# A mixture-of-experts stage on one Trainium2 core: token numbers loaded a block ahead, and the last down weights split into the gate's buffers

## Chip, cores and metric

The program runs on 1 core of one Trainium2 chip, as a single launch. The metric is the device time of that core in microseconds (us), over several executions. Before the change three executions took 2291.84, 2295.52 and 2298.25 us; the median is 2295.52 us.

## What is computed

The reference is one layer of a hybrid encoder (a gated convolution and a forgetting attention in parallel, then a mixture of experts) on 1024 tokens of width 1024. The change lies in the last part, in which each token goes through 2 of 32 experts. Its (token, expert) pairs are sorted by expert and cut into blocks of up to 128 rows with one expert each:

```python
def expert_block(args):
    e, xb = args
    h = jax.nn.silu(xb @ w_gate[e]) * (xb @ w_up[e])
    return h @ w_down[e]

ys = lax.map(expert_block, (blk_eid, xs)).reshape(P, D)
ys = ys * slot_w[:, None]
out = jnp.zeros((N + 1, D), ys.dtype).at[slot_tok].add(ys)[:N]
```

`w_gate[e]` and `w_up[e]` are 1024 by 512, `w_down[e]` is 512 by 1024, all float32.

## The kernel before

Every product is made of float32 operands that are split into a high and a low part of a type that TensorE takes, and of three matmuls: high with low, low with high, high with high (`split3`, L86 to L90). ScalarE (ACT) copies a weight's high part out of the raw float32 (`ex_whi`), VectorE (DVE) subtracts it from the raw to get the low part (`ex_wlo`, written over the raw data).

The expert stage is `experts`. A block b takes six weight halves of 1 MB: gate 0 and 1, up 0 and 1, down 0 and 1. SyncE (SP) loads them, each as soon as the same half of block b-2 has been used (raw and low parts have two sets of buffers, by the parity `par` of b; the high parts have one set of six). Rows come and go through GpSimd (POOL):

- `load_x(b)`: wait until x of block b-1 has been turned (`x_turned`), load 128 token numbers of 4 bytes into `slot_token` (L1627), wait for them (L1628), then gather those rows of `xn` into `x_sb` with an indirect DMA (L1629). `move_rows` picks a size of 64, 80, 96 or 128 rows by a branch on a count that it reads from the table in SBUF.
- `store_y(b)`: wait for `y_done`, store `y_sb` (L1636), wait for the store (L1638), and release `y_sb` (`y_free`).

TensorE (PE) runs in step b: the first half of gate, `turn_h(b-1)` (4 transposes, L1782), the second half of gate, the first half of up, `turn_x(b+1)` (8 transposes, L1776), the second half of up, and `down(b-1)`: 72 matmuls of 128x512 and 12 transposes. ACT's step b is y_out(b-2) (L1672), the high parts of down(b-1), h's high part (L1667), gate 0 of b+1, silu, gate 1 of b+1, x's high part (L1663), up of b+1. DVE's step has the low parts of the same, and `hidden(b)` (L1727), the product of silu(gate) and up, which `turn_h` takes.

The order on each engine is the order in which the code is written; `walk` writes steps 0 and 1 out, then a hardware loop over pairs of steps, then the last two steps. In this run there are 32 blocks, 0 to 31. After the last step come, on PE, `turn_h(31)` and `down(31)`; on ACT y_out(30), the high parts of down(31), h's high part, y_out(31); on DVE the low parts of down(31) and of h. Then `combine` gathers the stored y (POOL), adds it up (DVE) and stores the output (SP).

Of the kernel before, what the change touches and what calls it, by code (L numbers as in the profile page):

```python
# [28 lines left out]
I32 = mybir.dt.int32  # L29
ALU = mybir.AluOpType  # L30
ACT = mybir.ActivationFunctionType
AX = mybir.AxisListType

P = 128
# [39 lines left out]
def f32(ap):  # L74

    return ap.bitcast(F32)
# [1438 lines left out]
def experts(nc, mem, sem, ctx, io, dest, table, ids, scattered):  # L1515
# [10 lines left out]
    h_hi = mem.at("ex_hhi", base + 20480, [P, KE, P], F32R)  # L1526
    h_lo = mem.at("ex_hlo", base + 22528, [P, KE, P], F32R)
    h_sb = mem.at("ex_h", base + 24576, [P, DE])
    slot_token = mem.at("ex_slot_token", base + 26624, [P, 1], I32)
    y_sb = mem.at("ex_y", mem.size - 576 - 4160, [P, D])  # L1530
    ident = io["ident"]
    p_gate, p_up = (ctx.enter_context(nc.psum_tensor("ex_p" + n, [P, DE], F32)) for n in ("gate", "up"))
# [41 lines left out]
    def walk(eng, step):  # L1574

        pairs = eng.value_load(table[0:1, 2:3], min_val=SLOTS // P // 2 - 2, max_val=(MAXBLK + 1) // 2 - 2) + 2
        step(0, 0, 0)
        step(1, 1, 0)
        with eng.Fori(1, pairs - 1) as i:
            step(2 * i, 0, i)  # L1580
            step(2 * i + 1, 1, i)
        step(2 * pairs - 2, 0, pairs - 1)
        step(2 * pairs - 1, 1, pairs - 1, last=True)
        return pairs

    def early(b, count):
# [2 lines left out]
    with nc.Block() as block:  # L1589
        @block.sync  # L1590
        def _(sp):
            def load(unit, b, par):
                e = entry(sp, b, 0, NE - 1)
                for s in range(2):
                    if not early(b, 2):
                        gate(sp, (half_done, product_done)[s][unit], b - 1, passed)
                    w = io[weights[unit]][0][bass.ds(e, 1)].rearrange("o (p s k) c -> s p (o k c)", s=2, p=P)[s]
                    sp.dma_start(raw[par][2 * unit + s][:], w).then_inc(raw_in[par][2 * unit + s], 16)

            def step(b, par, i, last=False):  # L1600

                if early(b, 1):
                    load(GATE, 0, 0)
                    load(UP, 0, 0)
                    sp.wait_ge(x_in, 16)
                else:
                    load(DOWN, b - 1, 1 - par)
                if not last:
                    load(GATE, b + 1, 1 - par)
                    load(UP, b + 1, 1 - par)  # L1610

            pairs = walk(sp, step)
            load(DOWN, 2 * pairs - 1, 1)

        @block.gpsimd
        def _(pool):
            scatter_tokens(pool, io, dest, ids, range(NB // 2, NB), scattered)
            pool.sem_inc(y_free, 1)
            pool.wait_ge(scattered, 16 * 2 * NB)
            pool.wait_ge(x_clear, 1)  # L1620

            def load_x(b):

                first = entry(pool, b, 1, SLOTS)
                if not early(b, 1):
                    gate(pool, x_turned, b, pool_passed)
                pool.dma_start(slot_token[:], io["tokens"][bass.ds(first, P), :]).then_inc(token_in, 16)  # L1627
                pool.wait_ge(token_in, 16 * b + 16)  # L1628
                move_rows(pool, b, lambda n: pool.indirect_dma_start(  # L1629
                    x_sb[0:n, :], None, io["xn"],  # L1630
                    bass.IndirectOffsetOnAxis(ap=slot_token[0:n, :], axis=0)).then_inc(x_in, 16))

            def store_y(b):
                row = entry(pool, b, 1, SLOTS)
                gate(pool, y_done, b + 1, pool_passed)
                move_rows(pool, b, lambda n: pool.dma_start(io["ys"][bass.ds(row, n), :], y_sb[0:n, :])  # L1636
                          .then_inc(stored, 16))
                pool.wait_ge(stored, 16 * b + 16)  # L1638
                pool.sem_inc(y_free, 1)

            def step(b, par, i, last=False):
                if early(b, 1):
                    load_x(0)
                if not last:
                    load_x(b + 1)
                if not early(b, 2):
                    store_y(b - 2)

            pairs = walk(pool, step)
            store_y(2 * pairs - 2)  # L1650
            store_y(2 * pairs - 1)

        @block.scalar
        def _(act):
            def split(unit, s, b, par, i):
                act.wait_ge(raw_in[par][2 * unit + s], 16 * i + 16)
                if not early(b, 1):
                    act.wait_ge((half_done, product_done)[s][unit], b)
                act.activation(w_hi[2 * unit + s][:], raw[par][2 * unit + s][:], ACT.Copy).then_inc(whi, 1)  # L1659

            def x_split(b, par):
                act.wait_ge(x_turned, b + 1)
                act.activation(x_hi[par][:], p_xT[:], ACT.Copy).then_inc(xhi_done, 1)  # L1663

            def h_split(b):
                act.wait_ge(h_turned, b + 1)
                act.activation(h_hi[:], p_hT[:], ACT.Copy).then_inc(hhi_done, 1)  # L1667

            def y_out(b):
                act.wait_ge(down_done, b + 1)  # L1670
                act.wait_ge(y_free, b + 1)
                act.activation(y_sb[:], p_y[:], ACT.Copy).then_inc(y_done, 1)  # L1672

            def silu(b):
                act.wait_ge(gate_done, b + 1)
                act.activation(h_sb[:].rearrange("p (k q) -> p k q", k=KE),
                               p_gate[:].rearrange("p (q k) -> p k q", k=KE), ACT.Silu).then_inc(silu_done, 1)

            def step(b, par, i, last=False):
                following = i if par == 0 else i + 1  # L1680
                if early(b, 1):
                    for unit in (GATE, UP):
                        for s in range(2):
                            split(unit, s, 0, 0, 0)
                    x_split(0, 0)
                else:
                    if not early(b, 2):
                        y_out(b - 2)
                    for s in range(2):
                        split(DOWN, s, b - 1, 1 - par, i if par == 1 else i - 1)  # L1690
                    h_split(b - 1)
                if not last:
                    split(GATE, 0, b + 1, 1 - par, following)
                silu(b)
                if not last:
                    split(GATE, 1, b + 1, 1 - par, following)
                    x_split(b + 1, 1 - par)
                    split(UP, 0, b + 1, 1 - par, following)
                    split(UP, 1, b + 1, 1 - par, following)

            pairs = walk(act, step)
            y_out(2 * pairs - 2)
            for s in range(2):
                split(DOWN, s, 2 * pairs - 1, 1, pairs - 1)
            h_split(2 * pairs - 1)
            y_out(2 * pairs - 1)

        @block.vector
        def _(dve):
            def split(unit, s, b, par, last=False):  # L1710

                dve.wait_ge(whi, order(unit, b, last) + (s + 1))
                dve.tensor_tensor(w_lo[par][2 * unit + s][:], raw[par][2 * unit + s][:], f32(w_hi[2 * unit + s][:]),  # L1713
                                  ALU.subtract).then_inc(wlo, 1)

            def x_split(b, par):
# [11 lines left out]
                                  p_up[:].rearrange("p (q k) -> p k q", k=KE),  # L1728
                                  h_sb[:].rearrange("p (k q) -> p k q", k=KE), ALU.mult).then_inc(h_done, 1)

            def step(b, par, i, last=False):
                if early(b, 1):
                    for unit in (GATE, UP):
                        for s in range(2):
                            split(unit, s, 0, 0)
                    x_split(0, 0)
                else:
                    for s in range(2):
                        split(DOWN, s, b - 1, 1 - par)
                    h_split(b - 1)  # L1740
                if not last:
                    split(GATE, 0, b + 1, 1 - par)
                    split(GATE, 1, b + 1, 1 - par)
                    x_split(b + 1, 1 - par)
                hidden(b)
                if not last:
                    split(UP, 0, b + 1, 1 - par)
                    split(UP, 1, b + 1, 1 - par)

            dve.memset(x_sb[:], 0.0).then_inc(x_clear, 1)  # L1750
            pairs = walk(dve, step)
            for s in range(2):
                split(DOWN, s, 2 * pairs - 1, 1, last=True)
            h_split(2 * pairs - 1)

        @block.tensor
        def _(pe):
            def half(unit, s, b, par, x, outs, last=False):

                pe.wait_ge(wlo, order(unit, b, last) + (s + 1))  # L1760
                kt = KE if unit == DOWN else KT
                hi, lo = w_hi[2 * unit + s], w_lo[par][2 * unit + s]
                for kk in range(kt // 2):
                    k = s * (kt // 2) + kk
                    for c, out in enumerate(outs):
# [23 lines left out]
                for s in range(2):  # L1789
                    half(DOWN, s, b, par, (h_hi, h_lo), [p_y[:, 0:BANK], p_y[:, BANK:D]], last)  # L1790

            def step(b, par, i, last=False):
                x = (x_hi[par], x_lo[par])
                if early(b, 1):
                    turn_x(0)
# [5 lines left out]
                    turn_h(b - 1)  # L1801
                half(GATE, 1, b, par, x, [p_gate[:]])
                half(UP, 0, b, par, x, [p_up[:]])
                if not last:
                    turn_x(b + 1)
                half(UP, 1, b, par, x, [p_up[:]])
                if not early(b, 1):
# [154 lines left out]
```

## Time and profile before

| | |
|---|---|
| median of three executions | 2295.52 us (2291.84 to 2298.25) |
| the profiled execution, its own time | 2291.35 us |
| its span, first to last instruction | 2289.9 us |
| PE busy | 2057.3 us, 90% of the span |
| DVE, ACT, POOL busy | 48%, 38%, 7% |
| mean granted clock of TensorE | 0.951 of full speed |
| read from and written to HBM | 309.92 MB and 47.99 MB |

Times of the trace are microseconds from the start of the span. The expert stage runs from the first gather at 1608 us to the last y_out at 2238 us; `combine` takes the rest. "Idle before" is an engine's idle time ahead of an instruction, with what ended it; "issue" stands for a wait whose releaser the profile does not show, on POOL mostly the landing of a DMA. Matmul durations are modelled with a pipelined tail (0.39 us for one of 128x512 at full clock, while the next starts 0.227 us after it), so distances are taken from start to start.

### The profile page before, as it was taken

What the parts mean: (1) busy time and instruction counts of PE and PEld (TensorE: products, weight loads), DVE (VectorE), ACT (ScalarE), POOL (GpSimd) and SP (SyncE); (2) the same over time, 40 slices, a digit from 0 to 9 for tenths busy, and PEclk for the clock granted to TensorE, in tenths of its full rate; (3) what the DMA queues carried; (4) which work ended last, traced back from release to release, by engine and by line L of the source; (5) the groups of instructions that cost most, each with busy time, mean ns of one, the idle gap of its engine ahead of it and who ended that gap; (6) DMA issues with size and microseconds to landing.
All of it is one profiled execution on the core that took longest, in us unless ns stands there. A gap on an engine that the chain in (4) does not pass through costs nothing. (4 is left out here: it accounts for less than half of the span.)

```text
span 2289.9 us, 27022 instructions
## 1 busy us (share of the span) xinstructions
PE 2057.3 (90%) x9580; PEld 1634.7 (71%) x9580; DVE 1099.9 (48%) x1192; ACT 879.5 (38%) x1021; POOL 153.6 (7%) x210
## 2 busy tenths in 40 slices
PE   3999999999989999999999897991699999999980
PEld 3888887888868877766666586871578777877760
DVE  4313132111124442056666534334588888888863
ACT  4111111222223333234444412111467776777750
POOL 0000000000000000000000000003111111111103
PEclk9999999999999999989999998985799999999995
DMA  5552422644316545122233144212899999999945
GB/s 122 53 47 37 46 37 37 83 81 73 92 55 147 148 112 140 41 73 72 70 86 86 27 148 149 74 55 74 324 342 371 367 365 349 387 369 371 371 160 224
DMA packets 132992, 358.77 MB, mean 157 GB/s; under 512 B 16113, under 2 KB 74482, under 8 KB 108354
## 3 DMA queue, kind: packets, MB, share of 16 engines
q1 hardware_dynamic: 114242, 296.17, 43.4%
q0 software_dynamic: 18688, 61.78, 8.7%
q8 instruction: 38, 0.62, 0.1%
q14 instruction: 24, 0.20, 0.0%
HBM read 309.92 MB, written 47.99 MB: 156 GB/s over the span
## 5 line engine op out<-in xcount | busy, mean ns | idle before, releaser
L1713 DVE TENSOR_TENSOR ex_wlo<-ex_raw,ex_whi 128x2048 fp32r<-128x2048 f32 x192 | 430.9, 2284 | 108.1 <-ACT ex_whi L1659 108.1
L1659 ACT ACTIVATE ex_whi<-ex_raw 128x2048 fp32r<-128x2048 f32 x192 | 363.4, 1913 | 42.0 <-DMA ex_raw<-in_w_exp_gate_dram 29.2
L323 PE MATMUL cm_o<-h_hi,cm_wlo 128*128 128x512 f32 x640 | 213.0, 414 | 4.2 <-DVE c_lo L493 4.2
L323 PE MATMUL cm_o<-h_lo,cm_whi 128*128 128x512 f32 x640 | 211.4, 411 | 0.0
L323 PE MATMUL cm_o<-h_hi,cm_whi 128*128 128x512 f32 x640 | 211.1, 411 | 0.0
L1054 PE MATMUL at_o<-at_pt,vx 128*128 128x512 f32 (+4 forms) x448 | 179.5, 482 | 0.0
L776 PE MATMUL qk_mm<-qk_wlo,h_hi 128*128 128x512 f32 (+1 forms) x416 | 167.6, 403 | 9.0 <-DVE qk_wlo L659 9.0
L889 ACT ACTIVATE at_pt<-at_st 128x512 f32<-128x512 f32 (+4 forms) x224 | 101.1, 451 | 188.3 <-PE at_st L1040 147.4
L313 DVE TENSOR_TENSOR cm_wlo<-cm_raw,cm_whi 128x1024 fp32r<-128x1024 f32 x48 | 58.7, 1223 | 238.1 <-ACT cm_whi L309 237.1
L777 PE MATMUL qk_mm<-qk_whi,h_lo 128*128 128x512 f32 (+1 forms) x416 | 165.5, 398 | 0.0
L778 PE MATMUL qk_mm<-qk_whi,h_hi 128*128 128x512 f32 (+1 forms) x416 | 164.2, 395 | 0.0
L931 DVE TENSOR_REDUCE at_top<-at_s 128x1 f32<-128x352 f32 (+6 forms) x224 | 106.6, 507 | 85.9 <-PE at_s L1019 64.9
L323 PEld LDWEIGHTS cm_o<-h_hi,cm_wlo 128*128 128x128 f32 x640 | 110.9, 189 | 26.6 <-issue 4.6
L323 PEld LDWEIGHTS cm_o<-h_lo,cm_whi 128*128 128x128 f32 x640 | 111.1, 189 | 23.7
L323 PEld LDWEIGHTS cm_o<-h_hi,cm_whi 128*128 128x128 f32 x640 | 110.9, 189 | 22.5
L1034 PE MATMUL at_st<-at_qa,at_ka 128*128 128x512 f32 (+4 forms) x224 | 109.2, 487 | 1.3 <-DVE at_qb L952 1.3
L88 PE MATMUL ex_py<-ex_whi,ex_hlo 128*128 128x512 f32 x256 | 100.7, 393 | 7.7 <-DVE ex_hlo L1722 7.7
L88 PE MATMUL ex_pgate<-ex_whi,ex_xlo 128*128 128x512 f32 x256 | 103.7, 405 | 2.4 <-DVE ex_xlo L1718 2.4
L1776 PE MATMUL ex_pxT<-ident,ex_x 128*128 128x128 f32 x256 | 37.7, 294 | 75.4 <-DMA ex_x<-xn_scratch,ex_slot_token 75.3
L88 PE MATMUL ex_pup<-ex_whi,ex_xlo 128*128 128x512 f32 x256 | 104.9, 410 | 0.0
L1015 PE MATMUL at_s<-at_ka,at_qa 128*128 128x352 f32 (+6 forms) x224 | 103.1, 460 | 1.9 <-PEq L579 1.1
L89 PE MATMUL ex_pup<-ex_wlo,ex_xhi 128*128 128x512 f32 x256 | 101.6, 397 | 0.0
(291 smaller groups left out, 3834.1 us busy)
## 6 DMA issues: line engine op xcount, KB each, us to landing
ex_raw<-in_w_exp_gate_dram SPq DMA_DIRECT2D x64, 1024.0 KB, 8.6
ex_raw<-in_w_exp_up_dram SPq DMA_DIRECT2D x64, 1024.0 KB, 7.3
ex_raw<-in_w_exp_down_dram SPq DMA_DIRECT2D x64, 1024.0 KB, 7.5
cm_raw<-in_w_in_dram SPq DMA_DIRECT2D x40, 512.0 KB, 8.5
qk_raw<-in_w_in_dram SPq DMA_DIRECT2D x12, 1024.0 KB, 7.8
at_ka<-ka_scratch SPq DMA_DIRECT2D x32, 260.0 KB
qa_scratch<-qk_t POOLq DMA_DIRECT2D x8, 1024.0 KB, 13.7
at_qa<-qa_scratch SPq DMA_DIRECT2D x16, 512.0 KB
```

The source lines that it names most:

```text
L88: eng.matmul(out, w_lo, x_hi, start=start, stop=False)
L89: eng.matmul(out, w_hi, x_lo, start=False, stop=False)
L323: last = pe.matmul(out, w[s][:, k, :], y[:, k, c], start=(k == 0 and step == 0), stop=(k == KT - 1 and step == 2))
L776: pe.matmul(mm[t % 3][0:r, :], x_hi, w_lo[:, k, :], start=(k == 0), stop=False)
L777: pe.matmul(mm[t % 3][0:r, :], x_lo, w_hi[:, k, :], start=False, stop=False)
L778: last = pe.matmul(mm[t % 3][0:r, :], x_hi, w_hi[:, k, :], start=False, stop=(k == KT - 1))
L931: dve.tensor_reduce(top3[:, i, q:q + 1], ps[p % 2][:, 0:width], AX.X, ALU.max).then_inc(max_done, 1)
L1015: pe.matmul(out, qa[s][:, rows], ka[s][:, a:a + width], start=True, stop=False)
L1034: pe.matmul(out[0:r, first:BANK], ka[s][:, keys], qa[s][:, queries], start=True, stop=False)
L1054: pe.matmul(po[c][:, first:BANK], vx[h // 8][0:r, j, h % 8 // 2, columns], pt_sb[idx % 4][0:r, first:BANK], start=(j == 0), stop=(j == QB ...
L1659: act.activation(w_hi[2 * unit + s][:], raw[par][2 * unit + s][:], ACT.Copy).then_inc(whi, 1)
L1713: dve.tensor_tensor(w_lo[par][2 * unit + s][:], raw[par][2 * unit + s][:], f32(w_hi[2 * unit + s][:]), ALU.subtract).then_inc(wlo, 1)
```

## The change

1. `slot_token` becomes two buffers. The load of token numbers is a function of its own, `load_tokens`, and is issued after the gather of the block before: block b+2's numbers in step b, right behind the gather of block b+1. The gather waits for its numbers' semaphore as before.
2. In the last step (block 31) ACT copies the high parts of its down weights into `w_hi[0]` and `w_hi[1]`, gate's buffers, after silu, as soon as gate's product is done; DVE makes their low parts ahead of `hidden(31)`. SP's load of them moves into the step, in the same place of its order. After the last step ACT does h's high part first, then y_out(30), then y_out(31).

```diff
-    slot_token = mem.at("ex_slot_token", base + 26624, [P, 1], I32)
+    slot_token = [mem.at(f"ex_slot_token{i}", base + 26624 + 32 * i, [P, 1], I32) for i in range(2)]
...
-            def load_x(b):
-
+            def load_tokens(b, par):
                 first = entry(pool, b, 1, SLOTS)
+                pool.dma_start(slot_token[par][:], io["tokens"][bass.ds(first, P), :]).then_inc(token_in, 16)
+
+            def load_x(b, par):
+
                 if not early(b, 1):
                     gate(pool, x_turned, b, pool_passed)
-                pool.dma_start(slot_token[:], io["tokens"][bass.ds(first, P), :]).then_inc(token_in, 16)
-                pool.wait_ge(token_in, 16 * b + 16)
+                gate(pool, token_in, 16 * b + 16, pool_passed)
...
-            def step(b, par, i, last=False):
+            def step(b, par, i, left=2):
                 if early(b, 1):
-                    load_x(0)
-                if not last:
-                    load_x(b + 1)
+                    load_tokens(0, 0)
+                    load_x(0, 0)
+                    load_tokens(1, 1)
+                if left:
+                    load_x(b + 1, 1 - par)
+                if left > 1:
+                    load_tokens(b + 2, par)
                 if not early(b, 2):
                     store_y(b - 2)
...
+            def split_last(s, b, i):
+
+                act.wait_ge(raw_in[1][2 * DOWN + s], 16 * i + 16)
+                act.wait_ge((half_done, product_done)[s][GATE], b + 1)
+                act.activation(w_hi[s][:], raw[1][2 * DOWN + s][:], ACT.Copy).then_inc(whi, 1)
+
...
                     split(UP, 0, b + 1, 1 - par, following)
                     split(UP, 1, b + 1, 1 - par, following)
+                else:
+                    split_last(0, b, i)
+                    split_last(1, b, i)
 
             pairs = walk(act, step)
+            h_split(2 * pairs - 1)
             y_out(2 * pairs - 2)
-            for s in range(2):
-                split(DOWN, s, 2 * pairs - 1, 1, pairs - 1)
-            h_split(2 * pairs - 1)
             y_out(2 * pairs - 1)
...
-                if not last:
+                if left:
                     split(GATE, 0, b + 1, 1 - par)
                     split(GATE, 1, b + 1, 1 - par)
                     x_split(b + 1, 1 - par)
+                if not left:
+                    split(DOWN, 0, b, par, last=True)
+                    split(DOWN, 1, b, par, last=True)
                 hidden(b)
```

POOL's row in the loop, from the wait for a y store onwards, before. L1638 is that wait, L1628 the wait for the token numbers; only the first of the four sizes of a gather is shown.

```order
L1638 ISA
L1558 ISA
L1558 TENSOR_LOAD table_9358
L1558 ISA x2
L1627 REGISTER_ALU
L1627 DMA ex_slot_token_9647<-tokens_scratch 128x1
L1628 ISA
L1558 ISA
L1558 TENSOR_LOAD table_9358
L1558 ISA x2
L1563 COMPARE_AND_BRANCH
L1629 DMA ex_x_9639<-xn_scratch,ex_slot_token_9647 64x1024
```

And now:

```order
L1641 ISA
L82 ISA
L1558 ISA
L1558 TENSOR_LOAD table_9358
L1558 ISA x2
L1563 COMPARE_AND_BRANCH
L1632 DMA ex_x_9639<-xn_scratch,ex_slot_token0_9647 64x1024
```

The row from the last of the four sizes of that gather onwards:

```order
L1632 DMA ex_x_9639<-xn_scratch,ex_slot_token0_9647 128x1024
L1571 UNCONDITIONAL_BRANCH
L1558 ISA
L1558 TENSOR_LOAD table_9358
L1558 ISA x2
L1625 REGISTER_ALU
L1625 DMA ex_slot_token1_9648<-tokens_scratch 128x1
```
 The token load has moved from ahead of the gather to behind it, and no wait for it stands between the y store's wait and the gather except the one at its own, older numbers (L82).

ACT's row from the last step's silu to the end, before. `ex_h` is silu, `ex_y` y_out, `ex_hhi` h's high part.

```order
L1676 ACTIVATE ex_h_9646<-ex_pgate 128x512
L1672 ACTIVATE ex_y_9648<-ex_py 128x1024
L1659 ACTIVATE ex_whi4_9637<-ex_raw10_9619 128x2048
L1659 ACTIVATE ex_whi5_9638<-ex_raw11_9620 128x2048
L1667 ACTIVATE ex_hhi_9644<-ex_phT 128x512
L1672 ACTIVATE ex_y_9648<-ex_py 128x1024
```

And now:

```order
L1689 ACTIVATE ex_h_9646<-ex_pgate 128x512
L1672 ACTIVATE ex_whi0_9633<-ex_raw10_9619 128x2048
L1672 ACTIVATE ex_whi1_9634<-ex_raw11_9620 128x2048
L1680 ACTIVATE ex_hhi_9644<-ex_phT 128x512
L1685 ACTIVATE ex_y_9649<-ex_py 128x1024 x2
```

The two weight copies stand ahead of y_out(30) now, and h's copy ahead of both y_outs.

## Rows read from the trace of the kernel before

**Rows 1.** Waits, 1612 to 2195 us, PE: engine line waited for: us, times, longest

```profile
PE ex_pxT L1776 <- DMA ex_x<-xn_scratch,ex_slot_token: 75.3, 21, 44.3
```

**Rows 2.** Waits, 1500 to 2290 us, POOL, the same columns

```profile
POOL ex_slot_token L1627 <- issue: 250.8, 27, 11.1
POOL ex_x L1629 <- issue: 182.4, 32, 7.8
```

**Rows 3.** Timeline of PE: start, us, instruction; turns of x, one matmul before

```profile
1625.92 0.39 PE L90 MATMUL ex_pup<-ex_whi,ex_xhi 128*128 128x512 f32 x1
1629.28 1.42 PE L1776 MATMUL ex_pxT<-ident,ex_x 128*128 128x128 f32 x8 [2.97 <-DMA ex_x<-xn_scratch,ex_slot_token]
...
1973.51 1.04 PE L1776 MATMUL ex_pxT<-ident,ex_x 128*128 128x128 f32 x8
...
1991.22 1.04 PE L1776 MATMUL ex_pxT<-ident,ex_x 128*128 128x128 f32 x8
...
2157.96 1.09 PE L1776 MATMUL ex_pxT<-ident,ex_x 128*128 128x128 f32 x8 [0.96 <-DMA ex_x<-xn_scratch,ex_slot_token]
...
2194.96 1.09 PE L1776 MATMUL ex_pxT<-ident,ex_x 128*128 128x128 f32 x8 [0.83 <-DMA ex_x<-xn_scratch,ex_slot_token]
```

**Rows 4.** Timeline of POOL, one step and a half of the loop

```profile
2143.98 0.56 POOL L1627 DMA_DIRECT2D ex_slot_token<-tokens_scratch  x1 [10.53 <-issue]
2150.53 0.96 POOL L1629 DMA_INDIRECT ex_x<-xn_scratch,ex_slot_token  x1 [6.00 <-issue]
2152.68 0.55 POOL L1636 DMA_DIRECT2D ys_scratch<-ex_y  x1 [1.18 <-issue]
2161.93 0.58 POOL L1627 DMA_DIRECT2D ex_slot_token<-tokens_scratch  x1 [8.71 <-issue]
```

**Rows 5.** Landings by tile: token numbers, then x, then y, each from issue

```profile
DMA to landing us min/median/max: 2.3/6.5/10.2
...
DMA to landing us min/median/max: 3.8/8.2/10.2
...
DMA to landing us min/median/max: 2.8/8.0/9.7
```

**Rows 6.** Windows: us, engines' busy us (instructions), clock, DMA share, GB/s

```profile
1618.00:1660.00 42.00, 34.81 (x146) 28.36 (x146) 26.62 (x15) 25.01 (x18) 6.72 (x5) 0.90 1.01 397
1639.00:2195.00 556.00, 527.88 (x2457) 433.35 (x2455) 462.48 (x266) 410.07 (x295) 74.20 (x88) 0.99 0.98 366
1706.00:1765.00 59.00, 56.91 (x261) 47.00 (x262) 45.90 (x28) 41.82 (x30) 9.16 (x9) 0.95 0.92 344
1956.00:2009.00 53.00, 53.00 (x252) 43.87 (x250) 46.75 (x28) 41.64 (x31) 8.50 (x9) 1.00 1.01 382
```

**Rows 7.** Timeline of SP: gate loads of block 30

```profile
2151.31 3.54 SPq L1598 DMA_DIRECT2D ex_raw<-in_w_exp_gate_dram  x2
```

**Rows 8.** Timeline of ACT in the loop: y_out, then block 30's gate copy

```profile
2167.28 1.03 ACT L1672 ACTIVATE ex_y<-ex_py 128x1024 f32<-128x1024 f32 x1 [3.46 <-PE ex_py L90]
...
2172.29 1.92 ACT L1659 ACTIVATE ex_whi<-ex_raw 128x2048 fp32r<-128x2048 f32 x1
```

**Rows 9.** Timeline of ACT at the end of the stage

```profile
2210.22 0.60 ACT L1676 ACTIVATE ex_h<-ex_pgate 128x512 f32<-128x512 f32 x1 [0.81 <-PE ex_pgate L90]
2221.11 1.02 ACT L1672 ACTIVATE ex_y<-ex_py 128x1024 f32<-128x1024 f32 x1 [10.29 <-PE ex_py L90]
2222.03 3.70 ACT L1659 ACTIVATE ex_whi<-ex_raw 128x2048 fp32r<-128x2048 f32 x2
2225.62 0.59 ACT L1667 ACTIVATE ex_hhi<-ex_phT 128x512 fp32r<-128x512 f32 x1
```

**Rows 10.** Timeline of DVE at the end of the stage

```profile
2215.73 0.69 DVE L1727 TENSOR_TENSOR ex_h<-ex_pup,ex_h 128x512 f32<-128x512 f32 x1 [3.49 <-PE ex_pup L90]
2223.96 4.49 DVE L1713 TENSOR_TENSOR ex_wlo<-ex_raw,ex_whi 128x2048 fp32r<-128x2048 f32 x2 [7.54 <-ACT ex_whi L1659]
2228.37 0.69 DVE L1722 TENSOR_TENSOR ex_hlo<-ex_phT,ex_hhi 128x512 fp32r<-128x512 f32 x1
```

**Rows 11.** Timeline of PE at the end of the stage: turn of h, first and last of down(31)

```profile
2220.91 0.60 PE L1782 MATMUL ex_phT<-ident,ex_h 128*128 128x128 f32 x4
2229.19 0.79 PE L88 MATMUL ex_py<-ex_whi,ex_hlo 128*128 128x512 f32 x1 [7.68 <-DVE ex_hlo L1722]
...
2236.81 0.39 PE L90 MATMUL ex_py<-ex_whi,ex_hhi 128*128 128x512 f32 x1
```

More of the change, by code:

```diff
@@ L1581, in walk @@
             step(2 * i + 1, 1, i)
-        step(2 * pairs - 2, 0, pairs - 1)
-        step(2 * pairs - 1, 1, pairs - 1, last=True)
+        step(2 * pairs - 2, 0, pairs - 1, left=1)
+        step(2 * pairs - 1, 1, pairs - 1, left=0)
         return pairs
@@ L1607, in step @@
                     load(DOWN, b - 1, 1 - par)
-                if not last:
+                if left:
                     load(GATE, b + 1, 1 - par)
                     load(UP, b + 1, 1 - par)
-            pairs = walk(sp, step)
-            load(DOWN, 2 * pairs - 1, 1)
+                else:
+                    load(DOWN, b, par)
+            walk(sp, step)
         @block.gpsimd
@@ L1620, in _ @@
             pool.wait_ge(x_clear, 1)
-            def load_x(b):
+            def load_tokens(b, par):
                 first = entry(pool, b, 1, SLOTS)
+                pool.dma_start(slot_token[par][:], io["tokens"][bass.ds(first, P), :]).then_inc(token_in, 16)
+            def load_x(b, par):
                 if not early(b, 1):
                     gate(pool, x_turned, b, pool_passed)
-                pool.dma_start(slot_token[:], io["tokens"][bass.ds(first, P), :]).then_inc(token_in, 16)
-                pool.wait_ge(token_in, 16 * b + 16)
+                gate(pool, token_in, 16 * b + 16, pool_passed)
                 move_rows(pool, b, lambda n: pool.indirect_dma_start(
                     x_sb[0:n, :], None, io["xn"],
-                    bass.IndirectOffsetOnAxis(ap=slot_token[0:n, :], axis=0)).then_inc(x_in, 16))
+                    bass.IndirectOffsetOnAxis(ap=slot_token[par][0:n, :], axis=0)).then_inc(x_in, 16))
             def store_y(b):
@@ L1639, in store_y, with step @@
                 pool.sem_inc(y_free, 1)
-            def step(b, par, i, last=False):
+            def step(b, par, i, left=2):
                 if early(b, 1):
-                    load_x(0)
-                if not last:
-                    load_x(b + 1)
+                    load_tokens(0, 0)
[5 more added lines that the diff above has]
+                    load_tokens(b + 2, par)
                 if not early(b, 2):
@@ L1677, in silu, with step @@
                                p_gate[:].rearrange("p (q k) -> p k q", k=KE), ACT.Silu).then_inc(silu_done, 1)
-            def step(b, par, i, last=False):
+            def step(b, par, i, left=2):
                 following = i if par == 0 else i + 1
@@ L1691, in step @@
                     h_split(b - 1)
-                if not last:
+                if left:
                     split(GATE, 0, b + 1, 1 - par, following)
                 silu(b)
-                if not last:
+                if left:
                     split(GATE, 1, b + 1, 1 - par, following)
@@ L1699, in step @@
                     split(UP, 1, b + 1, 1 - par, following)
+                else:
+                    split_last(0, b, i)
+                    split_last(1, b, i)
             pairs = walk(act, step)
+            h_split(2 * pairs - 1)
             y_out(2 * pairs - 2)
-            for s in range(2):
-                split(DOWN, s, 2 * pairs - 1, 1, pairs - 1)
-            h_split(2 * pairs - 1)
             y_out(2 * pairs - 1)
@@ L1712, in split @@
                 dve.wait_ge(whi, order(unit, b, last) + (s + 1))
-                dve.tensor_tensor(w_lo[par][2 * unit + s][:], raw[par][2 * unit + s][:], f32(w_hi[2 * unit + s][:]),
+                high = w_hi[s if last else 2 * unit + s]
+                dve.tensor_tensor(w_lo[par][2 * unit + s][:], raw[par][2 * unit + s][:], f32(high[:]),
                                   ALU.subtract).then_inc(wlo, 1)
@@ L1729, in hidden, with step @@
                                   h_sb[:].rearrange("p (k q) -> p k q", k=KE), ALU.mult).then_inc(h_done, 1)
-            def step(b, par, i, last=False):
+            def step(b, par, i, left=2):
                 if early(b, 1):
@@ L1740, in step @@
                     h_split(b - 1)
-                if not last:
+                if left:
                     split(GATE, 0, b + 1, 1 - par)
@@ L1744, in step @@
                     x_split(b + 1, 1 - par)
+                if not left:
+                    split(DOWN, 0, b, par, last=True)
+                    split(DOWN, 1, b, par, last=True)
                 hidden(b)
-                if not last:
+                if left:
                     split(UP, 0, b + 1, 1 - par)
@@ L1751, in _ @@
             pairs = walk(dve, step)
-            for s in range(2):
-                split(DOWN, s, 2 * pairs - 1, 1, last=True)
             h_split(2 * pairs - 1)
@@ L1761, in half @@
                 kt = KE if unit == DOWN else KT
-                hi, lo = w_hi[2 * unit + s], w_lo[par][2 * unit + s]
+                hi, lo = w_hi[s if last else 2 * unit + s], w_lo[par][2 * unit + s]
                 for kk in range(kt // 2):
@@ L1790, in down, with step @@
                     half(DOWN, s, b, par, (h_hi, h_lo), [p_y[:, 0:BANK], p_y[:, BANK:D]], last)
-            def step(b, par, i, last=False):
+            def step(b, par, i, left=2):
                 x = (x_hi[par], x_lo[par])
@@ L1803, in step @@
                 half(UP, 0, b, par, x, [p_up[:]])
-                if not last:
+                if left:
                     turn_x(b + 1)
```

## The prediction

> **What bounds the kernel now.** I read the waits of PE in the expert stage first, because the change touches only this stage. PE waits there for one thing, the gathered x [rows 1]: 75.3 us in 21 waits. The longest, 44.3 us, is the start of the stage, before any block, and stays. The other 20 sum to 31.0 us. Next the timeline of PE: the turn of x of block 1 starts at 1629.28 and that of block 31 at 2194.96, 30 turns later [rows 3], so a step takes 565.68 / 30 = 18.86 us on average. Where no turn waits, a step takes 1991.22 - 1973.51 = 17.71 us [rows 3]. That is PE's own work.
>
> Why x is late is on POOL [rows 4]. From one token load to the next it takes 2161.93 - 2143.98 = 17.95 us, and all of it is one chain: the token load and the wait for it (6.55 us to the gather), the gather (2.15 us to the y store), the y store and the wait for it (9.25 us to the next token load). The gather lands 8.2 us (median) after its issue [rows 5]; 2150.53 + 7.4 is the turn at 2157.96, which had waited 0.96 us [rows 3]. So POOL's chain is about as long as PE's step, and where a landing is longer than here PE follows POOL. Summed up, POOL waits 182.4 us for token numbers, 5.7 us for each of 32 gathers [rows 2].
>
> **The change part by part.**
>
> *Token numbers a block ahead.* Still 32 loads of 512 bytes, with the same table reads; only the wait between load and gather goes. The load now costs POOL its issue behind the gather, 0.56 us and about 1 us of table read and branches, and lies beside the gather's flight. It has a whole step to land; its longest landing is 10.2 us [rows 5]. POOL's chain falls from 17.95 us to 17.95 - 6 = 12 us, so it must wait for PE instead. The place in a step, with T the start of a turn (2157.96): y_out ends at 2168.31 [rows 8], T + 10.4. Between two issues POOL needs some 1.2 us for table and branches (2.15 less the gather's 0.96) [rows 4]; I count 1.5. So the y store is issued at T + 11.9 and lands after 8.0 us (9.7 at most) [rows 5], T + 19.9; the gather is issued at T + 21.4, and it lands 8.2 us later, at T + 29.6, at worst (9.7 and 10.2) T + 33.3. The next but one turn needs it at T + 35.4. So no turn should wait, with 2 to 6 us to spare. The next work behind POOL's waits, the y store, is issued when y_done comes and is not held by them.
>
> Without waits: turn 1 starts when the matmul of 1625.92 is through, at 1626.15. Step 1 has no down product, 24 matmuls of 0.227 us less: 17.71 - 5.4 = 12.3 us. Then 29 steps of 17.71 us = 513.6 us. Turn 31 comes at 2152.0 instead of 2194.96: **42.9 us less**. This is more than the 31.0 us of waits, because each wait also exposes the tail of the matmul before it (0.17 us) and because the longer ones are followed by a stretch at 1.2 GHz: behind the 2.97 us wait the turn takes 1.42 us, behind the 0.96 us wait 1.09 us [rows 3].
>
> *What is late next: the weights.* A step moves 366 GB/s x 18.86 us = 6.90 MB [rows 6]. At 17.71 us that is 390 GB/s. The DMA engines are 0.98 busy over the whole loop and 1.01 in the stretch where no turn waits [rows 6]. So cover is thin. The bounds: 397 GB/s were moved over 42 us at the start (no y stores in it), 17.4 us a step, costing nothing; 366 GB/s, the present mean, 18.86 us. In the stretch without waits it was 382 GB/s over 53 us, 18.06 us a step. Against this stands a lead: gate of block 30 is issued at 2151.31 and copied at 2172.29 [rows 7, 8], 21 us, of which the flight takes 8.6; but at the start of the stage the queues are full and the lead is small, so I count only about 6 us of it, ACT's and DVE's own lead on PE (ACT waits 3.46 us for PE each step [rows 8]). With 382 GB/s: 30 x 0.35 - 6 = 4.5 us. I take this value, since that stretch is the one most like the new loop: **+4.5 us**, ends 0 and 30 x 1.15 - 6 = 28 us.
>
> The Trainium skill, "DMA: Bandwidth & Descriptors" (Specifications), gives HBM's share of one core as about 358 GB/s. By that rule a step would need 6.90 / 358 = 19.3 us and this part of the change would bring nothing. The trace disagrees: 366 GB/s over 556 us and 397 over 42 us [rows 6]. The measurement decides; by the rule the loop's rate could not rise, which is rival C.
>
> *The last down weights.* Now turn_h(31) is at 2220.91, and down(31) starts at 2229.19, since ACT does y_out(30), two copies (3.70 us) and h's copy [rows 9], DVE the two subtractions and h's [rows 10], and PE stands idle for 7.68 us [rows 11]. After the change the copies come behind silu (2210.8) and end at 2214.5; DVE's are done at 2217.2, and push hidden(31) from 2215.73 to 2217.2, which turn_h needs only at 2220.91 (3.0 us to spare with its 0.69 us). Then h's copy runs from 2221.6 to 2222.2, y_out(30) to 2223.1, h's low part to 2222.9, and down(31) starts at 2223.2: 6.0 us earlier. Its 24 matmuls take 7.6 us from first to last start now, partly at 1.2 GHz, and 23 x 0.227 = 5.2 us at 2.4 GHz. The wait ahead of them falls to about 1.7 us, between the two waits named above; I take the full clock: 2.4 us more, **8.4 us** together. The other end: the clock falls all the same (2.4 us back), and y_out(31) needs the y store of block 30, issued at about 2224.6 and landing after 2.8 (hidden) to 8.0 us, at most 4 us late. So 2 to 8.4 us. If the raw down weights land late, hidden(31) is held behind DVE's subtractions, and those 3.0 us go first.
>
> The rest (SP's order, the changed semaphores, `combine`) stays at 0: the same instructions in the same places, and SP's load of the last down weights keeps its place.
>
> **The sum.** -42.9 + 4.5 - 8.4, and 1 us for turns that wait once or twice near the start, where x took longest to land: -45.8 us. The profiled execution took 2291.35 us, so one like it would take 2245.6 us; the median before is 4.2 us above the profiled one, so the median goes to **2249.7 us**. A measurement of this kernel can tell about 0.3%, 7 us, from no change.
>
> **Rivals.**
>
> *A, PE alone bounds the loop* (397 GB/s holds): -51.3 us, 2244 us. For it: no weight is late anywhere in the loop now, and PE waits for x only. Against: the DMA engines are full already. 0.25.
>
> *B, the transfers bound the loop.* The busy share goes from 0.98 to 1.01 at most, 366 x 1.01 / 0.98 = 377 GB/s, 18.3 us a step, and halfway from there to the present 18.86 it is 18.6: 30 x 0.6 to 0.9 less 6, 12 to 21 us given back. 2257 to 2266 us. ACT would wait for raw weights, PE for low parts. The same price if deeper queues make x and y land 2 to 3 us later and the turns wait again. 0.25.
>
> *C, the memory gives no more than the present 366 GB/s* [rows 6]: a step stays at 18.86 us, the loop gains nothing but the lead of some 6 us, and the end its 8.4: 2281 us. Against: 382 and 397 GB/s in two stretches. 0.03. With the 358 GB/s of the Trainium skill's "DMA: Bandwidth & Descriptors" (Specifications) the step would be 19.3 us and the time about 2294 us.
>
> *D, slower: the y store and the gather crowd the weights.* Now POOL spaces its transfers by the token wait; after the change gather, token load and y store follow each other closely beside full weight queues. In the worst stretch, 1706 to 1765, only 344 GB/s were moved [rows 6]. From that rate as the loop's mean on, the step is 6.90 / 344 = 20.06 us: 30 x 1.2 = 36 us more, less 8.4 and 6, 2317 us. It decides from 363 GB/s downwards (19.0 us a step). Against: that stretch has a DMA share of 0.92, so the queues were empty part of the time, because PE waited. 0.02.
>
> *E, the change does not do what it says*: the gather is still behind the y store's wait on POOL. If that alone holds it, a step's x is late as now and only the end gains: 2287 us. The chain of 12 us speaks against it. 0.02.
>
> My forecast, with the loop a little above PE's own work, has 0.43. Forecast and A lie in 2244 to 2252, B in 2257 to 2266. The range goes from 2240 to 2267 us and leaves out C, D, E, and tails of A and B. Faster by over 0.3%: 0.95; within: 0.03; slower: 0.02.
>
> **What would show it.** PE's waits at the turn of x fall from 31 us to under 4, and steps take 17.7 to 18.1 us. POOL's wait ahead of the gather is for the y store, and the token wait is gone. The rate of the loop rises above 380 GB/s. If B is right, ACT shows waits for raw weights, and PE for low parts, late in the stage. At the end PE idles under 2 us ahead of down(31), and its first matmuls are at 2.4 GHz. I am wrong if the turns of x still wait 1 us each, or if the rate stays at 366.

## The result and the profile after

The changed kernel takes 2242.3 us (median of 4, 2239.35 to 2244.77), the kernel before 2293.89 us beside it: a ratio of 0.9772, 95% interval 0.9752 to 0.9792, 51.6 us less. The profiled execution took 2241.69 us, its span is 2240.2 us.

Waits in the expert stage of the changed kernel, 1612 to 2160 us (as [rows 1]), of POOL, PE and ACT:

```profile
POOL ex_x L1632 <- issue: 265.5, 31, 11.6
POOL ys_scratch L1639 <- issue: 189.5, 29, 7.2
...
PE ex_pxT L1792 <- DMA ex_x<-xn_scratch,ex_slot_token: 44.3, 1, 44.3
...
ACT ex_whi L1666 <- DMA ex_raw<-in_w_exp_gate_dram: 3.0, 6, 0.8
...
POOL ex_slot_token L1625 <- issue: 1.3, 6, 0.3
...
ACT ex_whi L1666 <- DMA ex_raw<-in_w_exp_up_dram: 1.0, 4, 0.3
ACT ex_whi L1666 <- DMA ex_raw<-in_w_exp_down_dram: 0.5, 1, 0.5
```

Of 21 waits for x one is left, the start. The turns of x on PE's timeline (as [rows 3]), of blocks 0, 1, 29, 30 and 31:

```profile
1612.56 1.97 PE L1792 MATMUL ex_pxT<-ident,ex_x 128*128 128x128 f32 x8 [44.34 <-DMA ex_x<-xn_scratch,ex_slot_token]
...
1626.76 1.03 PE L1792 MATMUL ex_pxT<-ident,ex_x 128*128 128x128 f32 x8
...
2117.77 1.03 PE L1792 MATMUL ex_pxT<-ident,ex_x 128*128 128x128 f32 x8
...
2135.48 1.03 PE L1792 MATMUL ex_pxT<-ident,ex_x 128*128 128x128 f32 x8
...
2153.20 1.04 PE L1792 MATMUL ex_pxT<-ident,ex_x 128*128 128x128 f32 x8
```

From block 1 to block 31 it is 526.4 us (565.7 before), and the last step takes 17.72 us. POOL's round in the loop (as [rows 4]):

```profile
2103.89 0.96 POOL L1632 DMA_INDIRECT ex_x<-xn_scratch,ex_slot_token  x1 [8.90 <-issue]
2105.15 0.56 POOL L1625 DMA_DIRECT2D ex_slot_token<-tokens_scratch  x1 [0.30 <-issue]
2111.83 0.55 POOL L1639 DMA_DIRECT2D ys_scratch<-ex_y  x1 [6.12 <-issue]
2120.59 1.88 POOL L1632 DMA_INDIRECT ex_x<-xn_scratch,ex_slot_token  x1 [8.21 <-issue]
```

The gather comes 8.8 us after the y store, with no token load between. Landings from issue, of the token loads alone (L1625), of x and of y:

```profile
DMA to landing us min/median/max: 2.3/7.7/8.6
...
DMA to landing us min/median/max: 3.9/8.7/9.5
...
DMA to landing us min/median/max: 2.9/6.5/7.3
```

The first line of [rows 5] is not of token loads alone: it is of every transfer that writes or reads the token numbers, and so has the 32 gathers in it. The token loads of the kernel before (L1627) by themselves:

```profile
DMA to landing us min/median/max: 2.3/4.9/6.9
```

So token loads land later than before (7.7 us, was 4.9), and it costs nothing. Windows (as [rows 6]):

```profile
1639.00:2152.00 513.00, 513.00 (x2434) 427.14 (x2434) 454.61 (x262) 405.19 (x292) 77.94 (x86) 1.00 1.02 397
```

PE is busy in all of the 513 us, at the full clock, and 397 GB/s flow. At the end of the stage, ACT (as [rows 9]) and PE (as [rows 11]):

```profile
2168.38 0.60 ACT L1689 ACTIVATE ex_h<-ex_pgate 128x512 f32<-128x512 f32 x1 [0.82 <-PE ex_pgate L90]
2168.88 3.71 ACT L1672 ACTIVATE ex_whi<-ex_raw 128x2048 fp32r<-128x2048 f32 x2
2179.70 0.60 ACT L1680 ACTIVATE ex_hhi<-ex_phT 128x512 fp32r<-128x512 f32 x1 [7.12 <-PE ex_phT L1798]
2180.20 1.02 ACT L1685 ACTIVATE ex_y<-ex_py 128x1024 f32<-128x1024 f32 x1
2187.23 1.02 ACT L1685 ACTIVATE ex_y<-ex_py 128x1024 f32<-128x1024 f32 x1 [6.01 <-PE ex_py L90]
```

```profile
2179.07 0.60 PE L1798 MATMUL ex_phT<-ident,ex_h 128*128 128x128 f32 x4
2181.46 0.49 PE L88 MATMUL ex_py<-ex_whi,ex_hlo 128*128 128x512 f32 x1 [1.79 <-ACT ex_y L1685]
...
2186.80 0.39 PE L90 MATMUL ex_py<-ex_whi,ex_hhi 128*128 128x512 f32 x1
```

PE idles 1.79 us ahead of the last product, was 7.68, and its first matmul takes 0.49 us, was 0.79 at 1.2 GHz: the clock has not fallen (granted clock 1.00 from 2160 to 2190 us). The two profiled spans add up: the start came 0.7 us later; from turn 0 to turn 31 it is 540.6 us, was 583.1 (-42.4); from turn 31 to the last y_out 34.0, was 42.3 (-8.2 before rounding); the rest 53.0, was 52.7. Together -49.7, the difference of the spans.

### The profile page after: what moved, and what is told of

It is laid out like the page before. It is cut to its first block and busy times, and to the rows that moved or that the text cites. A ratio compares the mean times of both kernels' runs of the same rounds, so it can differ in the third digit from the quotient of the medians.

```text
span 2240.2 us, 27054 instructions
## 1 busy us (share of the span) xinstructions
PE 2042.9 (91%) x9580; PEld 1630.6 (73%) x9580; DVE 1098.3 (49%) x1192; ACT 879.9 (39%) x1021; POOL 159.6 (7%) x210
## 5 line engine op out<-in xcount | busy, mean ns | idle before, releaser
L90 PE MATMUL ex_pgate<-ex_whi,ex_xhi 128*128 128x512 f32 x256 | 100.8, 394 | 0.0
L89 PE MATMUL ex_pgate<-ex_wlo,ex_xhi 128*128 128x512 f32 x256 | 100.4, 392 | 0.0
```

## Experiments

Theory 1: POOL's round, all its waits in a row, set the step; any 6 us out of it make PE the bound. Theory 2: only the token wait between turn and gather counts, since x comes later by it, and the rest of POOL's round does not. Beside them the question of the transfers, which the prediction charged 4.5 us. "The kernel before" in each result was run beside it (2293.2 to 2294.9 us).

**Each part alone.** e1 has the token loads a block ahead and the old end:

```diff
                 if not last:
-                    load_x(b + 1)
+                    load_x(b + 1, 1 - par)
+                if not last and not second:
+                    load_tokens(b + 2, par)
```

> The token loads a block ahead alone; the end of the stage as before. If the two parts add up and the loop's part is what the turns of the changed kernel say (turn 31 comes 42.4 us earlier from turn 0), this run is 42 to 43 us faster than the kernel before, and 8 us slower than the changed one. If the end's part depends on the loop (or the loop's on it), the difference to the changed kernel is not 8 us.

Measured: 2252.33 us, ratio 0.9815 (0.9791 to 0.9838), 41 us faster. From turn 0 to turn 31 it is 541.6 us, 41.5 less than before. The loop's part is as expected within the spread of the runs; the difference to the changed kernel is 10 us, where 8 were expected.

e2 is the changed kernel with `load_x` as before:

```diff
-                    load_x(b + 1, 1 - par)
-                if left > 1:
-                    load_tokens(b + 2, par)
+                    load_x(b + 1)
```

> The last down weights' high parts in gate's buffers alone; token loads as before. Expected 8.3 us faster than the kernel before: 6 us of idle PE and 2.4 us of matmuls at 1.2 GHz. Rival: without the full queues of the changed loop nothing differs, so also 8.3; if the clock falls behind the remaining wait of PE, 6 us.

Measured: 2284.08 us, ratio 0.9960 (0.9937 to 0.9982), 9.2 us faster, with an interval of 4 to 14 us. From turn 31 to the last y_out it is 34.0 us, as in the changed kernel, and PE waits 1.79 us there too. The parts sum to 50.1 us of the 51.6: within e2's interval they do not lean on each other.

**Which of the two moves at the end.** e4:

```diff
-            h_split(2 * pairs - 1)
             y_out(2 * pairs - 2)
+            h_split(2 * pairs - 1)
             y_out(2 * pairs - 1)
```

> The changed kernel with y_out(30) ahead of h's high part on ACT after the last step; the weights' copies stay early. y_out (1.0 us) starts 0.5 us before h could be copied (the down product of block 30 ends ahead of the turn of h), so h's copy is about 0.5 us later, PE starts the last down product 0.5 us later or, since it waits for y_out as well, no later at all: h's low part would be the last, 2182.0 instead of 2181.5. Expected 0 to 0.6 us slower than the changed kernel. So the gain of the end is from the copies' place, not from the order of the two. Rival: the order is what matters; then 1 us or more.

Measured: 2244.04 us, ratio 0.9776 (0.9752 to 0.9800); the changed kernel's ratio is 0.9772, so no difference can be told. PE's wait ahead of the last product in its timeline:

```profile
2186.74 0.49 PE L88 MATMUL ex_py<-ex_whi,ex_hlo 128*128 128x512 f32 x1 [1.97 <-DVE ex_hlo L1737]
```

1.97 us for h's low part instead of 1.79 us for y_out. The gain of the end is from the early copies; the order of the two behind them is worth 0.2 us.

**The wait moved, not removed.** e3:

```diff
                 if left > 1:
                     load_tokens(b + 2, par)
+                    gate(pool, token_in, 16 * b + 48, pool_passed)
```

> The changed kernel, but POOL waits for the token numbers right behind their load, after the gather, not ahead of it. Theory 1 (POOL's round sets the step: all its waits in a row, wherever they stand): a round is gather 1.9, token load 0.6, its landing 7.7 (less in emptier queues, 5), some 1.2 to the y store, its landing 6.4 to 8, 1.5 to the next gather, together 17.5 to 20 us, so turns wait for x again, steps take about 18.5 to 19.5 us, and 25 to 45 us of the gain are lost: 2267 to 2287 us. Theory 2 (only what stands between a turn and its gather counts): the wait behind the gather is beside the gather's flight and costs nothing, 2242 us.

Measured: 2267.27 us, ratio 0.9875 (0.9843 to 0.9908), 25 us slower than the changed kernel. Its waits, 1612 to 2195 us:

```profile
PE ex_pxT L1793 <- DMA ex_x<-xn_scratch,ex_slot_token: 58.3, 11, 44.9
...
ACT ex_y L1686 <- POOLq L1642: 12.0, 3, 4.4
```

The same load with its wait behind the gather, where no gather needs it, brings 10 waits for x back, 13.4 us, and makes ACT wait for the release of `y_sb` (12.0 us), because the y store is issued late. From turn 0 to turn 31 it is 561.1 us, 20.5 more than in the changed kernel. One round of POOL, late in the stage:

```profile
2132.03 0.96 POOL L1632 DMA_INDIRECT ex_x<-xn_scratch,ex_slot_token  x1 [6.09 <-issue]
2133.29 0.56 POOL L1625 DMA_DIRECT2D ex_slot_token<-tokens_scratch  x1 [0.29 <-issue]
2142.38 0.55 POOL L1639 DMA_DIRECT2D ys_scratch<-ex_y  x1 [8.53 <-issue]
2149.77 1.01 POOL L1632 DMA_INDIRECT ex_x<-xn_scratch,ex_slot_token  x1 [6.83 <-issue]
```

Gather to token load 1.3 us, to the y store 9.1, to the next gather 7.4: 17.7 us, all of PE's step, with nothing to spare for a longer landing. y_out of this round had ended at 2132.5, 10 us before its store was issued. Theory 2, by which this costs nothing, falls. Theory 1 had 25 to 45 us; 25 is its lower end. Of the 26 us that e3 is ahead of the kernel before, 6.6 are the end of the stage, which it has in common with the changed kernel. The three steps after the start, where the second chain of e8 (below) counts, are 9 us shorter than before. From turn 3 on a step takes 18.41 us, where the kernel before takes 18.87 and the changed one 17.71: token loads and y stores land after 6.8 and 5.4 us (medians), together 12.2, and 4.9 and 8.0, together 12.9, before. So in the loop itself about six tenths of the gain are lost.

**Another wait taken out of the round.** e8, from the kernel before:

```diff
-                pool.wait_ge(stored, 16 * b + 16)
+
+            def release_y(b):
+                gate(pool, stored, 16 * b + 32, pool_passed)
                 pool.sem_inc(y_free, 1)
...
                 if not early(b, 2):
+                    release_y(b - 3)
                     store_y(b - 2)
```

> The kernel before, token loads and their wait in their old place, but POOL waits for a y store one step later, after the next gather, instead of at once (one more load of 512 bytes at the start makes the count positive). Theory 1 (POOL's round sets the step): the round falls by 8 us to 10 us, the token wait is short enough beside PE's step, and the loop takes 17.7 to 17.9 us a step: 35 to 43 us faster than before, 2251 to 2259 us. Theory 2 (the token wait between turn and gather is what makes x late): nothing is gained, 2294 us.

Measured: 2266.59 us, ratio 0.9889 (0.9865 to 0.9913): 28 us faster by the medians, 20 to 31 by the interval, with each token wait in its place between turn and gather. So theory 2 falls here too. But it is less than the 35 to 43 us of theory 1. The turns of blocks 1 and 2, two turns in the loop, and the POOL round between those:

```profile
1631.90 1.97 PE L1783 MATMUL ex_pxT<-ident,ex_x 128*128 128x128 f32 x8 [7.32 <-DMA ex_x<-xn_scratch,ex_slot_token]
...
1650.48 1.97 PE L1783 MATMUL ex_pxT<-ident,ex_x 128*128 128x128 f32 x8 [4.75 <-DMA ex_x<-xn_scratch,ex_slot_token]
...
1867.23 1.04 PE L1783 MATMUL ex_pxT<-ident,ex_x 128*128 128x128 f32 x8
...
1885.30 1.10 PE L1783 MATMUL ex_pxT<-ident,ex_x 128*128 128x128 f32 x8 [0.21 <-DMA ex_x<-xn_scratch,ex_slot_token]
```

```profile
1869.02 0.56 POOL L1627 DMA_DIRECT2D ex_slot_token<-tokens_scratch  x1 [7.01 <-PE ex_pxT L1783]
1875.64 2.44 POOL L1629 DMA_INDIRECT ex_x<-xn_scratch,ex_slot_token  x1 [6.06 <-issue]
```

POOL waits for PE now, 7 us a round, so its round is short enough. What is left is the second chain, from turn to turn: 1.8 us to the token load, 6.6 to the gather, 9.7 from there to the next turn: 18.1 us, against PE's 17.71. The token wait was part of two chains, POOL's round and this one; the change cuts both, e8 only the first, and e3 only the second. In the loop the second chain costs little: from turn 3 to turn 31 a step of e8 takes 17.85 us on average (18.87 before), as theory 1 had it. Most of what is missing is lost at the start, where PE's own steps are short (14.2 and 12.8 us in the changed kernel): e8 waits 7.3 us at the turn of block 1, where the kernel before waited 2.97 [rows 3], and 4.75 at block 2, together 12.1 of its 14.0 us of waits for x.

**What the weights' transfers do to POOL's round.** e5 is the kernel before, and e6 the changed one, with half of every weight loaded. DVE subtracts the high part from itself, so both leave out half of the weights and all their low parts:

```diff
-                    sp.dma_start(raw[par][2 * unit + s][:], w).then_inc(raw_in[par][2 * unit + s], 16)
+                    sp.dma_start(raw[par][2 * unit + s][:, 0:HALF // 2], w2).then_inc(
+                        raw_in[par][2 * unit + s], 16)
...
-                act.activation(w_hi[2 * unit + s][:], raw[par][2 * unit + s][:], ACT.Copy).then_inc(whi, 1)
+                act.activation(w_hi[2 * unit + s][:].rearrange("p (a c) -> p a c", a=2), twice(raw[par][2 * unit + s]), ACT.Copy).then_inc(whi, 1)
...
```

> The kernel before with half of every weight loaded (512 KB instead of 1 MB); ACT reads that half twice, DVE subtracts the high part from itself, so low parts are zero and half of the weights is left out, while every engine instruction has its size. Theory Q (the token load takes 4 to 7 us because the queues are full of weights): it lands after 2.5 to 3 us and y in 3 to 4 us, POOL's round falls to about 11 us, no turn waits, and the loop takes 17.71 us a step with the token wait in its old place: about 43 us faster than before, 2251 us. Rival: the load's time is its own (128 elements of 4 bytes); then turns still wait and less than 10 us are gained.

Measured: 2255.27 us, ratio 0.9841 (0.9816 to 0.9865), 39.6 us faster. In its loop PE's step is 17.71 us, and beside the start only two waits for x are left, at the turns of blocks 1 and 2, at most 2.5 us each, 4.9 us together. Landings of the token loads alone (L1631), x and y, then the loop's window:

```profile
DMA to landing us min/median/max: 2.2/3.2/6.3
...
DMA to landing us min/median/max: 3.8/7.1/9.6
...
DMA to landing us min/median/max: 2.8/5.2/6.8
```

```profile
1660.00:2130.00 470.00, 470.00 (x2229) 390.99 (x2228) 415.70 (x240) 367.91 (x265) 84.81 (x80) 1.00 0.71 211
```

At 211 GB/s the token load's median falls from 4.9 to 3.2 us, y's from 8.0 to 5.2 us, 4.5 us together, and from block 4 on no turn waits, without any change of order. So a good part of the time in POOL's round was the weights in the queues. Of the expected landings the token load's was nearly met (2.5 to 3 us), the y store's was not (3 to 4 us). Where the queues are empty, at the stage's start (3 GB/s from 1604 to 1607 us of the kernel before), a token load lands after 2.3 us; the Trainium skill's "DMA: Bandwidth & Descriptors" (Anatomy of one DMA — SWDGE (gpsimd) path) gives such a DMA a fixed cost of about 2.0 us, which agrees with that one and not with the median of 4.9 us beside full queues.

> The changed kernel with the same halved weights. The step of the changed kernel is PE's own 17.71 us, so nothing is gained beyond some 0 to 1 us at the start: 2241 to 2242.5 us. Rival (the transfers hold the changed loop somewhere): several us faster.

Measured: 2242.06 us, ratio 0.9776 (0.9748 to 0.9804): nothing gained that could be told. From turn 0 to turn 31 it is 540.8 us, in the changed kernel 540.6: the transfers cost its loop nothing. Its token loads land after 5.4 us at 212 GB/s, where e5 has 3.2 at 211; they go out right behind a gather now, and so a part of the rise from 4.9 to 7.7 us is likely that place, not the rate.

**How much room the transfers have.** e7, on the changed kernel:

```diff
         with eng.If(n < 65):
-            dma(64)
+            dma(P)
         with eng.Else():
-            with eng.If(n < 81):
-                dma(80)
...
+            dma(P)
```

> The changed kernel with every gather and every y store at 128 rows instead of 64 to 128 (mean 72.5): 0.45 MB more in each step, 7.48 MB. Weights landed every 17.38 us per block while the queues were full, which is 404 GB/s. Theory (the changed loop has 2% of room in the transfers): 7.48 MB take 18.5 us a step, the weights come late, ACT waits for raw weights, and the loop is 29 x 0.8 = 23 us longer, less a few us of lead: 2260 to 2267 us, with POOL's round at about 14 us still hidden. Rival (room is larger, since 128-row stores use the engines better): under 5 us.

Measured: 2244.51 us, ratio 0.9794 (0.9764 to 0.9823), the same as the changed kernel; my 2260 to 2267 us are refuted. e9 is the same edit on the kernel before:

> The kernel before with every gather and y store at 128 rows. In the changed kernel 128 rows made weight packets shorter (0.330 to 0.313 us each) and the y store longer (6.5 to 8.1 us). If POOL's round is what counts, it is then token load 6.5, gather 2.2, y store 9.5 or more: at least as long as before, 18.9 us a step or up to 1 us more: 2294 to 2325 us. Rival (the queues' crowding sets every landing, and full-width transfers ease it): token loads and y stores land sooner and the kernel is 5 to 20 us faster.

Measured: 2340.46 us, ratio 1.0226 (1.0183 to 1.0269), 47 us slower, more than the range. First e7's window of the loop, then e9's waits, 1612 to 2260 us, and its landings of y:

```profile
1660.00:2130.00 470.00, 470.00 (x2228) 391.09 (x2227) 415.23 (x240) 368.29 (x265) 55.52 (x80) 1.00 1.02 420
```

```profile
PE ex_pxT L1770 <- DMA ex_x<-xn_scratch,ex_slot_token: 63.6, 20, 5.4
```

```profile
DMA to landing us min/median/max: 2.9/9.6/11.6
```

The changed loop takes 0.45 MB more a step, at 420 GB/s, and hides it. The loop before does not: its y store lands after 9.6 us instead of 8.0, which is on POOL's round and makes 48 us in 30 rounds, and 20 waits of up to 5.4 us sum to 63.6 us, where 20 summed to 31.0 us before [rows 1]. (Its token loads alone take 5.0 us, as before; the 6.5 expected was the line with gathers in it.) It is the clearest sign for theory 1: the same bytes are free or cost 47 us, by whether POOL's round is the bound.

e10 and e11 (one execution each) widen only the y stores or only the gathers of the changed kernel, by a second function beside `move_rows` that always takes 128 rows:

> The changed kernel with only the y stores at 128 rows. Time as the changed kernel, 2242 us. Which transfer lengthens the weight packets: if it is the narrow store, the rate rises to about 405 to 410 GB/s with weights leading by as much as with all at 128 rows, and the y store lands after 8 us; if it is the narrow gather, weight packets stay at 0.33 us and ACT waits for raw weights more often than now (11 times, 4.5 us).

Measured: 2246.93 us. Its waits for raw weights and its window:

```profile
ACT ex_whi L1674 <- DMA ex_raw<-in_w_exp_down_dram: 41.2, 40, 1.9
ACT ex_whi L1674 <- DMA ex_raw<-in_w_exp_gate_dram: 40.1, 54, 1.3
...
ACT ex_whi L1674 <- DMA ex_raw<-in_w_exp_up_dram: 12.8, 34, 0.6
```

```profile
1660.00:2130.00 470.00, 469.78 (x2225) 389.50 (x2224) 415.60 (x237) 372.99 (x263) 68.33 (x80) 1.00 1.02 399
```

> The changed kernel with only the gathers at 128 rows. Time as the changed kernel, 2242 us. If the narrow gather lengthens the weight packets, they fall to about 0.313 us and the y store lands in 6.5 us; if the narrow store does, they stay at 0.33 us.

Measured: 2240.95 us, with 2.0 us of waits of ACT for raw weights in the loop, and this window:

```profile
1660.00:2130.00 470.00, 470.00 (x2229) 391.00 (x2228) 413.73 (x240) 368.27 (x265) 71.57 (x81) 1.00 1.00 410
```

From 1700 to 2130 us the mean weight packet of 8 KB took 0.330 us in the changed kernel, 0.328 with wide stores, 0.318 with wide gathers and 0.313 with both (0.328 also in e1 and e4, which move what the changed kernel moves). So it is the narrow gather that lengthens the other packets. e10 and e11 move the same bytes, and come to 399 and 410 GB/s. With narrow gathers 399 GB/s is the limit: weights come late all the time (94 us of ACT's waits). ACT's and DVE's lead absorbs this for two thirds of the stage; from block 22 on PE's steps reach 18.6 us, and from turn 1 to turn 31 2.3 us are lost. So the changed kernel, at 397 GB/s, is close to its limit, though it pays nothing. With wide ones 420 GB/s is not yet it. Why a gather of 64 rows disturbs more than one of 128 stays open; where 420 ends was not tried.

## Why the prediction came out as it did

- *PE waits for x, and POOL's chain makes it late.* Right, by e3, e8, e5 and e9. The second chain through the token wait, from turn to turn, is not in the prediction; e8 shows it, mostly at the start. The forecast of 42.9 us for the loop measured 42.4 from turn 0 to turn 31, and 41 us in e1.
- *A gather issued at T + 21.4, x there at T + 29.6.* Of the block gathered at 2120.6, T is 2100.1 (turn 31 less three steps of 17.71), so the gather is at T + 20.5, and no turn waited. The time is within 1 us of the forecast, in part by luck. The y store was issued at T + 11.8 and landed 6.5 us later, at T + 18.2, not at T + 19.9. But the gather waits for the turn of the block before as well, which this chain left out: it ends at 2118.8, T + 18.7. In 17 of the last 28 rounds the turn is the later of the two, so the sign "POOL's wait ahead of the gather is for the y store" holds for 11 of them. From the later one to the gather it is some 2 us, not 1.5. The "longest landing" of a token load, 10.2 us, was that of a gather; the longest token load took 6.9 us, and nothing in the sum hangs on it.
- *The end, 8.4 us.* 8.2 us in the profile, 9.2 us in e2. The clock stayed at full, of the two ends the one that I had taken. That was a choice between two values, and luck has a part in it: behind the same wait of 1.79 us the clock did fall in e3 (shown in the last section). And the y store of block 30 did not hold y_out(31).
- *What is late next: the weights, + 4.5 us.* This step missed. It cost 0 (e6). The rate of 382 GB/s that I took for the new loop was no limit: nothing in that stretch waited for a weight. The first window at 397 GB/s was the better row; with narrow gathers the limit is 399 (e10), with wide ones not even 420 (e7). The DMA share misled me as well: 0.98 looked like 2 to 3% of room, and the rate went up by 8% (366 to 397), then by 15% (420), at a share of 1.02. It counts time in which packets are in flight, and these get shorter when less disturbs them (8 KB packets: 0.344 us before, 0.330 in the changed kernel, 0.313 in e7). Rival A, 2244 us, is what happened, against a forecast of 2249.7.
- *One us for turns near the start.* Also 0: turn 1 came 14.2 us after turn 0 with no wait.
- *The median 4.2 us above the profiled execution.* It was 0.6 us above it in the changed kernel. Against the forecast of 2249.7 us the 7.4 us are so made up: 4.5 of the weights, 1 of the turns near the start, 3.6 of this, less 1.7 of small differences the other way (start, step 1, end and rest).
- *The rate is fixed* (rival C). The Trainium skill's "DMA: Bandwidth & Descriptors" (Specifications) has about 358 GB/s of HBM per core; the trace disagrees with 397 over 513 us, and 420 over 470 us in e7.
- *E and D.* Neither happened.

## What to carry to other kernels

A small load that an engine waits for in its round costs its landing in full queues (4.9 us in the median here, 2.3 in empty ones), not its bytes; issue it a round ahead. Add up the waits of the engine that issues the transfers as one round, and compare it with the bound engine's step; then look for a second chain through the same wait, as two were cut at once here. Take the limit of the transfers from a stretch in which something waits for them, not from the rate or the busy share of a loop that another engine holds back.

## What the runs showed of the hardware

- A gather by indirect DMA of 64 to 96 rows lengthens 8 KB packets of other transfers beside it more than one of 128 rows (mean 0.330 and 0.318 us). With narrow gathers 399 GB/s was all that could be had (e10); with 128 rows for everything 420 GB/s flowed (e7), and hardly any weight was late.
- A wait of 7.68 us ahead of the last product lowered TensorE's granted clock to 0.5 (1.2 GHz), and cost 2.3 us in the 24 matmuls behind it. Behind a wait of 1.79 us it stayed at full (2.4 GHz) in the changed kernel, e2, e6 and e7, and they took 5.3 to 5.4 us from first to last start. In e3, behind the same 1.79 us, it fell for 3.4 us, and they took 7.0 us; why only there stays open. e3's matmuls about the fall, and its window:

```profile
2203.70 0.49 PE L88 MATMUL ex_py<-ex_whi,ex_hlo 128*128 128x512 f32 x1 [1.79 <-ACT ex_y L1686]
...
2205.20 0.63 PE L88 MATMUL ex_py<-ex_whi,ex_hlo 128*128 128x512 f32 x1
```

```profile
2205.20:2208.60 3.40, 3.40 (x9) 2.67 (x8) 0.00 (x0) 0.00 (x0) 0.28 (x1) 0.50 0.35 77
```
